# Stick-breaking prompt attention: values loaded as 128 overlapping rows, output product one step later

## The edit

Values of a full block now come as 128 rows, that is one row more: the row ahead of the block's first key goes to partition 0. Rows overlap between blocks (the last key of one block is loaded again as partition 0 of the next). The hand-written source pattern `rows(b, n)` starts at key b * KB - 1 and takes P rows of n blocks of 128 columns. Block 0 has no row ahead of it, so it is loaded apart, partitions 1 to 112 and then 113 to 127. Block 16 comes as 16 rows. Late loads of a pair stay two DMAs, early ones become three in place of one.

Partition 0 of `v` now holds a value that must not count. GpSimd no longer clears it at the start; it waits for the loads of a pair's late or early half and then clears partition 0 of those blocks (640 or 1536 elements), eight times in all, each announced by `v_set`, for which PE now waits in place of `v_in`.

Independently, the output product is put off by one step: iteration s does score(s), apply(s-3), carry(s-1), and the loop has one iteration more.

```diff
+        SPLIT = 113
...
         def load_values(eng, i, late):
             cols = slice(i * P, (i + 1) * P)
+            rows = lambda b, n: bass.AP(vb_dram.tensor, (b * KB - 1) * VB + cols.start, [[VB, P], [KB * VB, n], [1, P]])
             if late:
-                eng.dma_start(v[1:REST + 1, i, NFULL], vb_dram[NFULL * KB:SEQ - 1, cols]).then_inc(v_in[i][0], 16)
-            blocks = slice(FIRST, NFULL) if late else slice(0, FIRST)
-            eng.dma_start(v[1:, i, blocks], vb_dram[blocks.start * KB:blocks.stop * KB, cols].rearrange("(b k) d -> k b d", k=KB)
-                          ).then_inc(v_in[i][int(not late)], 16)
+                eng.dma_start(v[0:REST + 1, i, NFULL], vb_dram[NFULL * KB - 1:SEQ - 1, cols]).then_inc(v_in[i][0], 16)
+                eng.dma_start(v[:, i, FIRST:NFULL], rows(FIRST, PART)).then_inc(v_in[i][0], 16)
+                return
+            eng.dma_start(v[:, i, 1:FIRST], rows(1, FIRST - 1)).then_inc(v_in[i][1], 16)
+            for at, to in ((1, SPLIT), (SPLIT, P)):
+                eng.dma_start(v[at:to, i, 0], vb_dram[at - 1:to - 1, cols]).then_inc(v_in[i][1], 16)
...
             pool.memset(k[:, :, :, 0:1], 0.0)
-            pool.memset(v[0:1], 0.0)
             pool.memset(total[:], 0.0)
             pool.drain()
             pool.sem_inc(zeros_set, 1)
+            for g in range(0, NPAIR, 2):
+                for n in range(2):
+                    for i in (g, g + 1):
+                        pool.wait_ge(v_in[i][n], (32, 48)[n])
+                        pool.memset(v[0:1, i, (FIRST, 0)[n]:(NB, FIRST)[n]], 0.0).then_inc(v_set[i][n], 1)
...
                 if b == NFULL:
-                    pe.wait_ge(v_in[i][0], 32)
+                    pe.wait_ge(v_set[i][0], 1)
...
                 if b == FIRST - 1:
-                    pe.wait_ge(v_in[i][1], 16)
+                    pe.wait_ge(v_set[i][1], 1)
...
-            for s in range(N + 2):
+            for s in range(N + 3):
                 if s < N:
                     score(s)
-                if s >= 2:
-                    apply(s - 2)
+                if s >= 3:
+                    apply(s - 3)
                 if 1 <= s < N + 1:
                     carry(s - 1)
```

More of the change, by code:

```diff
@@ L626, in prompt_attention @@
         q_in, gate_in = ([st.sem(f"{s}{i}") for i in range(NPAIR)] for s in ("q_in", "gate_in"))
-        k_in, v_in = ([[st.sem(f"{s}{i}{n}") for n in range(2)] for i in range(NPAIR)] for s in ("k_in", "v_in"))
+        k_in, v_in, v_set = ([[st.sem(f"{s}{i}{n}") for n in range(2)] for i in range(NPAIR)] for s in ("k_in", "v_in", "v_set"))
         q_scaled, scores, exps, logs = (st.sem(s) for s in ("q_scaled", "scores", "exps", "logs"))
```

## The computation

```
z = einsum('nqhd,nshd->nhqs', q_blk, kf) * scale + bf
mask = key_pos[None, :] < q_pos[:, None]
log_1m = where(mask, log_sigmoid(-z), 0)
log_rest = cumsum(log_1m, axis=3, reverse=True) - log_1m
a = where(mask, exp(log_sigmoid(z) + log_rest), 0)
out = einsum('nhqs,nshd->nqhd', a, vf)
```

## Where the time went without the edit

| what | us |
|---|---|
| three runs: median (lowest to highest) | 1410.79 (1409.9 to 1429.87) |
| the profiled execution, whole | 1413.35 |
| its span on core 1, the slowest | 1411.6 |
| spans of the other cores | 1381.9 to 1408.4 |
| prompt attention on core 1, from its first DMA to the last product's start | 530.7 to 800.4 |

### Profiler output for the unedited kernel

One profiled execution on the slowest core, in us unless ns is written; L12 is line 12 of the kernel. 1 busy time (PEld: TensorE's weight loads), 2 busy tenths in 40 slices (PEclk: granted clock), 3 DMA queues, 4 the chain that ended last, 5 costly groups with the idle time before them and its releaser, 6 DMA issues. The chain is left out here.

```text
span 1411.6 us, 18315 instructions; the slowest of 8 cores (1381.9 to 1411.6 us)
## 1 busy us (share of the span) xinstructions
PE 1102.9 (78%) x6873; PEld 922.1 (65%) x6873; DVE 649.9 (46%) x1313; ACT 553.1 (39%) x996; POOL 222.4 (16%) x217
## 2 busy tenths in 40 slices
PE   1999799869999951529959659984856999389997
PEld 1999799868989951314534313433745888289996
DVE  4783111316545532315645506652472454156763
ACT  4442101315444541316646515532333554244443
POOL 4440000022111102000000056802004500000000
PEclk9999899989999985758988868996977999699998
DMA  5451122521220112103100196821533441363551
GB/s 150 105 138 47 65 85 79 172 82 28 97 94 20 61 65 62 42 23 78 43 22 10 28 334 228 302 81 35 115 92 98 101 103 28 107 226 124 176 175 37
DMA packets 131570, 139.67 MB, mean 99 GB/s; under 512 B 47502, under 2 KB 107914, under 8 KB 129946
## 3 DMA queue, kind: packets, MB, share of 16 engines
q1 hardware_dynamic: 118509, 94.21, 23.6%
q0 software_dynamic: 9216, 33.56, 6.9%
q10 hardware_dynamic: 3757, 10.73, 2.0%
HBM read 113.38 MB, written 25.09 MB: 98 GB/s over the span
## 5 line engine op out<-in xcount | busy, mean ns | idle before, releaser
L273 PE MATMUL projg_acc<-xh,projg_w_hi 128*128 128x412 f32 (+2 forms) x352 | 123.9, 352 | 10.9 <-POOL projg_w_lo L307 10.9
L942 POOL DMA_INDIRECT sattn_kvp<-in_pool,sattn_index x64 | 79.2, 1237 | 302.5 <-DVE sattn_index L1106 268.8
L274 PE MATMUL projg_acc<-xl,projg_w_hi 128*128 128x412 f32 (+2 forms) x352 | 121.9, 346 | 0.0
L275 PE MATMUL projg_acc<-xh,projg_w_lo 128*128 128x412 f32 (+2 forms) x352 | 121.9, 346 | 0.0
L273 PE MATMUL proj_acc<-xh,proj_w_hi 128*128 128x412 f32 (+2 forms) x256 | 85.6, 334 | 13.7 <-DVE proj_w_lo L307 13.7
L737 PE MATMUL pattn_out<-pattn_a,pattn_v 128*64 128x264 f32 (+2 forms) x272 | 45.2, 412 | 64.0 <-DMA pattn_v<-out_vb 61.6
L307 POOL TENSOR_TENSOR projg_w_lo<-projg_w_raw,projg_w_hi 128x1024 fp32r<-128x1024 f32 x12 | 37.9, 3161 | 326.5 <-ACT projg_w_hi L303 326.5
L275 PE MATMUL proj_acc<-xh,proj_w_lo 128*128 128x412 f32 (+2 forms) x256 | 85.3, 333 | 0.0
L274 PE MATMUL proj_acc<-xl,proj_w_hi 128*128 128x412 f32 (+2 forms) x256 | 85.2, 333 | 0.0
L709 PE MATMUL pattn_z<-pattn_q,pattn_k 64*128 64x264 f32 (+2 forms) x272 | 49.3, 441 | 45.7 <-DVE pattn_q L805 27.6
L719 PE MATMUL pattn_z<-pattn_sp,consts 128*128 128x264 f32 (+2 forms) x272 | 79.9, 413 | 1.9 <-DVE pattn_sp L840 1.9
(11 more groups left out here) (324 smaller groups left out, 2777.6 us busy)
## 6 DMA issues: line engine op xcount, KB each, us to landing
finish_w_raw<-in_w_finish SPq DMA_DIRECT2D x48, 512.0 KB, 3.8
tmp_gdn_kv<-projg_y ACTq DMA_DIRECT2D x8, 1028.0 KB, 5.5
proj_w_raw<-in_w_proj SPq DMA_DIRECT2D x16, 512.0 KB, 5.1
gdn_kv<-tmp_gdn_kv SPq DMA_DIRECT2D x16, 512.0 KB
rows_x<-in_x SPq DMA_DIRECT2D x15, 512.0 KB, 5.0
projg_w_raw<-in_w_gdn SPq DMA_DIRECT2D x12, 512.0 KB, 4.0
out_vb<-rows_out SPq DMA_DIRECT2D x16, 260.0 KB, 5.1
out_k<-proj_out SPq DMA_DIRECT2D x4, 1028.0 KB, 4.8
```

What stands on the lines that cost most here:

```text
L273: pe.matmul(out, w_hi(c), x_hi(c), start=(c == 0), stop=False)
L274: pe.matmul(out, w_hi(c), x_lo(c), start=False, stop=False)
L275: mm = pe.matmul(out, w_lo(c), x_hi(c), start=False, stop=(c == KC - 1))
L942: pool.indirect_dma_start(kvp[:, b, p], None, pool_dram, bass.IndirectOffsetOnAxis(ap=at, axis=0)).then_inc(page_in[b][p // (NP // 2)], 16)
```

## Expected

Value loads on one DMA engine, with keys queued behind them, were taken to bound the attention stage. 79.7 + 5.8 + 10.4 - 2 = 93.9 us saved, from 1410.79 to 1317 us, range 1303 to 1338.

## On the chip

Run time went down by 6.5%.

The changed kernel takes 1325.62 us (median of 4 runs, 1322.06 to 1327.6). Against the kernel before the ratio is 0.9353, with a 95% interval of 0.9256 to 0.945: faster by some 6.5% (the two medians alone give 6.0%). The forecast was 1317 in a range of 1303 to 1338. In the profiled executions the span of core 1 goes from 1411.6 to 1325.6 us, 86.0 less.

A forecast was written before the change was run, and what follows sets the result against it.

The forecast's parts named there:

- The bound, and the four stalls: Attention stage: value loads on one DMA engine make PE wait four times; all four waits go, 79.7 us.
- the key wait: PE's second stall, before a score of block 11: a key load queued behind values on SP, 18.1 us.
- The check by 4.06 MB: Four pairs' values at 22 GB/s take 185 us, ending near the last stall's end at 744.33.
- Restarts: TensorE's slow steps at the low clock after three of the stalls disappear, 5.8 us.
- The late product: Output product one step later no longer waits for ACT's weights: 0.185 us in each of 56 full steps, 10.4 us.
- PE's own work: PE's carry, score, bias and apply in a full step, without waits, put at 2.21 us.
- The other limit of the prediction: Full step's loop through ACT and DVE, 2.27 us a step, taken as the new step time.
- The first rival: Full steps: another wait replaces the output product's, carry starts where it did; 1327 us, chance 0.24.
- The clearing: GpSimd's eight memsets of partition 0 may hold back DVE lines; 2 us lost, bounds 0 and 8.6.
- The second: Rival: one feeding stall of 13.8 us stays in the attention stage; 1331 us, chance 0.09.
- The third: Rival: the overlapped value loads are not spread over DMA engines; 1409 us, no change, chance 0.04.
- The fourth: Rival: TensorE without rests is kept at 1.2 GHz in the attention stage; 1443 us, chance 0.03.

The follow-up runs named there:

- rows_127_1: The changed kernel with each 128-row value load cut into 127 rows and one row; stage 260.05 us, whole 1434.29 us in one run.
- rows_112_15: The kernel before with each value load cut into 112 and 15 rows, output product still two steps behind; stage 185.5 us, whole 1325.81 us, ratio 0.9393.
- loads_only: The changed kernel with the output product put back to two steps behind; stage 185.35 us, whole 1328.46 us, ratio 0.9443.
- rows_112_15_late: The kernel before with value loads cut into 112 and 15 rows and the output product three steps behind; stage 182.1 us, ratio 0.9349.
- rows_122_6: The changed kernel with each 128-row value load cut into 122 rows and 6; stage 195.6 us, whole 1336.8 us in one run.

## Afterwards

### Why the prediction was right, point by point

**The bound, and the four stalls (79.7 us).** Right, and shown from both sides: 127 rows bring the stalls back with all the rest of the change in place (rows_127_1), and a split load without the rest removes them (rows_112_15). That the key wait was the queue behind the values is borne out with them: its 18.1 us went too, and no edit touched a key load. (The check by 4.06 MB takes 254 and 762 KB at 1000 bytes, where they are units of 1024; by bytes it is 4.16 MB and 189 us. Nothing hangs on it.)

**Restarts (5.8 us).** Right as far as the runs tell: no stall, no restart; in the changed kernel's stretches shown after the first 20 us the clock is 1.00. The term was not measured by itself; loads_only, with stalls and restarts gone and the clearing in, won 85.4 us (270.75 to 185.35), where 79.7 + 5.8 - 2 is 83.5.

**The late product (10.4 us).** This is the term that was mis-sized. It measured 2.3 to 3.4 us, and comes for the most part from the change of pairs, where the clock stays up, and only 0.02 us a step from full steps. The range held all the same, because the term is 10.4 of 93.9; that the edit won anything was luck, since the prediction has no word on the change of pairs. The step that failed is PE's own work: "0.16 (bias, its 0.41 less the wait)". I took the 0.25 us ahead of the output product for idle time of PE, because a wait ended then. PE was still busy with score and bias product, and its own work is 2.45 us a step and not 2.21. The other limit of the prediction, 2.27 us for the loop through ACT and DVE, was never reached: without the bias product PE's own 2.33 still lies above it. The trace of before could have told me. At its change of pairs there is a step whose weights were ready 0.24 us before the product began (704.78 + 0.41 is 705.19), and it began 0.41 us after the bias product all the same:

```profile
704.78 0.41 ACT L762 ACTIVATE pattn_a<-pattn_z 128x284 f32<-128x284 f32 x1 [1.37 <-PE pattn_z L722]
...
705.02 0.48 PE L711 MATMUL pattn_z<-pattn_bias_rows,pattn_is_key 64*128 64x264 f32 x2
...
705.43 0.20 PEld L737 LDWEIGHTS pattn_out<-pattn_a,pattn_v 128*64 128x64 f32 x4 [0.24 <-ACT pattn_a L762]
```

The first rival had the time (1327) and the right idea, that something else holds the step where it is, but named the wrong thing: the carry's wait for `sp`. It was PE's own work.

**The clearing (2 us).** Small, as forecast, and smaller still. The changed kernel's stage is 1 us longer than that of rows_112_15_late, but that is mostly not clearing: step 0 comes 15.8 us after the stage's start against 14.8, because the load of the bias, which DVE needs first, was in by 8.3 us against 7.2; from there to step 0 both take some 7.5 (medians of cores). Why the bias came later, no run shows. From step 6 to step 33, where the later clearings meet full steps, the changed kernel takes 66.9 us and rows_112_15_late 66.4, which leaves 0.5 us for the clearing. With the product two behind there is no such difference (66.9 in loads_only and in rows_112_15). What it does can be seen line by line. These are from the changed kernel's timeline, GpSimd's clearing and DVE's copy of the total beside it:

```profile
540.40 1.37 POOL L697 MEMSET pattn_v<- 1x1536 f32 x1 [5.17 <-DMA pattn_v<-out_vb]
...
540.67 1.13 DVE L848 COPY pattn_sp<-pattn_total 1x32 f32<-1x32 f32 x1
...
542.15 0.17 DVE L848 COPY pattn_sp<-pattn_total 1x32 f32<-1x32 f32 x1
```

The same copy takes 1.13 us beside the clearing, and ends with it at 541.8, and 0.17 alone. That is the rule of the Trainium skill (SBUF — State Buffer, Who interferes with whom) that the prediction weighed, on a second operation; the trace agrees. On this core two later clearings held a copy of the total in the same way (1.49 us at 546.78, 1.54 at 569.00, where 0.30 and 0.42 are usual). The price stayed small because only some of the eight clearings meet such a line.

**The sum.** 79.7 + 5.8 + 2.3 - 0.5 is 87.3 us, with the first two as forecast and the others as measured; the stage lost 87.7. The forecast's 93.9 was too much by 8.1 in the late product, and too little by 1.5 in the clearing.

**The rivals.** The first had the result, for another reason. The second (one feeding stall stays) is out: PE waits for no load. The third (not spread) is out by the windows. The fourth (the low clock) is out: 1.00 through the dense steps. What the prediction says beside the third, that two engines would already be enough to bring the values in 90 us, was wrong: rows_122_6 took 110 us and left 11.5 us of waits.

### What to carry to other kernels

When a DMA shows a share near one sixteenth, look at the row counts of both sides before the queue's order: a load of 127 rows ran on one engine, and cutting it in 112 and 15 was enough. A wait that the view ascribes to another engine is worth only what the waiting engine could have done in it: find a step in which the named releaser came early, and see whether the gap is still there. And when two limits stand at the same place, removing either one alone shows nothing.

### What the runs showed of the hardware

A load on one engine held up what the same issuer sent behind it, also loads that use all engines (21.26 and 35.66 us on SP in the earlier trace rows). On ACT it held up ACT's own computing as well (21.73 us in rows_127_1). One engine moved 22 GB/s with pieces of 512 bytes, two 45.

A product on 64 rows a head began 0.36 us after another such product of 0.71 us, one on 128 rows only 0.65 us after it, so that leaving out a product between them, to which 0.41 us had seemed to belong, won 0.12.

A change of program order that saved 0.02 us in a full step kept the granted clock at 1.00 through a stretch of tiny products on all of 24 cores, where with the old order it fell on 21 of 24. In rows_112_15 a fall cost 2.1 to 2.4 us, and two of its cores with nearly the same busy time came out on either side.
